# Matrix products whose moving operand and accumulator are walked in two halves by turns

## The chip, the cores and the metric

The kernel runs on one core of a Trainium2 chip. The metric is the device time of one execution in microseconds (us), and less is better. An engine is named as in the profile: PE is TensorE, which multiplies matrices (PEld is its loading of stationary operands), DVE is VectorE, ACT is ScalarE, POOL is GpSimd, and SP issues the transfers.

## The reference

A decoder trunk of two layers over 256 tokens of width 2048. What matters here are its large products, all in float32:

```
for l in range(DEPTH):                      # DEPTH = 2
    h = rms_norm(x, attn_norm_w[l])
    proj = h @ w_in[l]                      # 2048 -> 4624 columns
    ...                                     # sliding-window attention and a Mamba-2 mixer
    mixed = concatenate([attn, ssm], -1) @ w_out[l]     # 2048 -> 2048
    x = x + mixed
    h = rms_norm(x, ffn_norm_w[l])
    ff = (silu(h @ w_gate[l]) * (h @ w_up[l])) @ w_down[l]   # 2048 -> 5632 -> 2048
    x = x + ff
```

## The kernel before

**How a product is made.** Every float32 operand is split into a high part and a low part of a shorter float format that PE multiplies in one pass (`w_hi` and `w_lo` of a weight, `h_hi`/`h_lo`, `m_hi`/`m_lo` and `f_hi`/`f_lo` of an activation). A product is the sum of three: high by high, low by high, high by low.

**Pairs.** Weights come in pieces of 256 rows by 512 columns, 512 KB each, called pairs. SP issues a transfer for a pair into one of four slots of `raw`, ACT casts it to the high part (line 822), DVE subtracts to get the low part (line 1063), and PE uses both. Semaphores tie these together: ACT and DVE run three pairs ahead of PE (`LEAD = 3`), and ACT may write a slot of the high part only when PE has used the pair that was in it (`pair_used`). PE waits for `lo_split` ahead of each pair.

**Two forms of product.** For the input projection (`w_in`, nine groups of 512 columns), the output projection (`w_out`, four groups, n = 0 to 3) and the down projection (`w_down`, four groups), `products` holds 128 tokens of the activation stationary and moves 512 weight columns: 12 matmuls of 128x512 in each pair (line 500). The output is a whole PSUM bank of 512 float32 values. For gate and up (11 chunks c of 512 columns each, first the gate's eight pairs and then the up's eight), `products_turned` holds 128 weight columns stationary and moves the 256 tokens of the activation: 24 matmuls of 128x256 in each pair (line 673). Its output is half a bank, `ps[:, bank + m // 2, m % 2 * TOK:(m % 2 + 1) * TOK]`. One group is eight pairs, and adds into one pair of banks over its 96 or 192 matmuls. The banks alternate between two pairs from group to group.

**What sets the order.** It is written out by hand. PE's program runs through the pairs in order, with small matmuls of attention, mixer and transposes put behind given pairs. In the output groups n = 1 to 3 the only other PE work is `turn_x`, eight transposes behind the second pair (line 509), and in the up groups c = 1 to 3 there is none. When a group is done, DVE reads its banks: `add_mixed` for an output group, `form_ff` for an up group, in plain column order.

**Where operands lie.** `w_hi`, `w_lo`, `w_hi_s`, `w_lo_s` hold a row of 512 columns (2 KB of a partition) for each slot and each of two row blocks. `h_hi` and `h_lo` hold 256 tokens (1 KB) for each of 16 row blocks. The moving operand is one such row, read from its first value to its last.

Of the kernel before, what the change touches and what calls it, by code (L numbers as in the profile page):

```python
# [26 lines left out]
P = 128  # L27
# [6 lines left out]
RING = 4  # L34
# [5 lines left out]
def hybrid_decoder(nc, x, attn_norm_w, w_in, q_norm_w, k_norm_w, sinks, conv_w, conv_b, dt_bias, a_log,  # L40
# [3 lines left out]
    TOK = T * P  # L44
# [11 lines left out]
    PPG = KT // 2  # L56
# [27 lines left out]
    def bank_of(layer, idx):  # L84

        return 2 * ((layer * GROUPS_ALL + idx) % 2)
# [4 lines left out]
    def out_bank(layer, n):  # L91
        return bank_of(layer, G_IN + n)

    def gate_bank(layer, c):
        return bank_of(layer, G_IN + DCH + 2 * c)

    def up_bank(layer, c):
        return bank_of(layer, G_IN + DCH + 2 * c + 1)
# [12 lines left out]
    with ctx:  # L111
# [6 lines left out]
        ps = ctx.enter_context(nc.psum_tensor("ps", [P, 8, N], F32))  # L118
# [77 lines left out]
        m_hi = f_hi = nc.alloc_sbuf_tensor_at("f_hi", [P, FT, TOK], F32R, offset=at_hi)  # L196
        m_lo = f_lo = nc.alloc_sbuf_tensor_at("f_lo", [P, FT, TOK], F32R, offset=at_lo)
# [293 lines left out]

        @block.tensor
        def _(pe):
            def products(slot, pair, rows, bank, lhs_hi, lhs_lo, first, last):

                pe.wait_ge(lo_split, pair + (1 + RING))
                for k in range(2):
                    for lhs, w in ((lhs_hi, w_hi), (lhs_lo, w_hi), (lhs_hi, w_lo)):
                        for t in range(T):
                            done = nc.tensor.matmul(ps[:, bank + t, :], lhs[:, rows + k, t * P:(t + 1) * P],  # L500
                                                    w[:, slot, k, :],
                                                    start=(first and k == 0 and w is w_hi and lhs is lhs_hi),
                                                    stop=(last and k == 1 and w is w_lo))
                done.then_inc(pair_used, 1)
# [13 lines left out]
            def turn_x(layer, norm, n):  # L518

                if norm == 1:  # L520
                    pe.wait_ge(mixed_added, layer * DCH + (n + 1))
                elif layer == 0:
                    pe.wait_ge(x_landed[n], 16)
                else:
                    pe.wait_ge(down_added, (layer - 1) * DCH + (n + 1))
                if n >= 2:
                    pe.wait_ge(h_lo_ready, layer * 16 + (norm * 8 + 2 * (n - 1)))
                turned(4 + 2 * (n % 2), chunk_tiles(lambda t: xr[:, t, n * N:(n + 1) * N]), xT_psum, 2)
# [109 lines left out]
            def turn_p(layer, a):  # L638
                pe.wait_ge(p_scaled, layer * 8 + (a + 1))
                if a:  # L640
                    pe.wait_ge(ma_lo, layer * 8 + a)
                turned(4, [(half * N + i * P, sc[:, a % 2, half, i * P:(i + 1) * P])
                           for half in range(2) for i in range(3)], pT_psum)

            def weigh_v(layer, a):


                pe.wait_ge(pT_act, layer * 8 + (a + 1))
                pe.wait_ge(pT_dve, layer * 8 + (a + 1))
                j = 2 * a // Q_PER_KV  # L650
                for keys in range(T):
                    for half in range(2):
                        last = nc.tensor.matmul(ps[half * HEAD:(half + 1) * HEAD, 4, keys * P:TOK], vtok[:, keys, j, :],  # L653
                                                pT[:, half, keys * TOK:TOK + keys * P], start=(keys == 0),
                                                stop=(keys == T - 1))
                last.then_inc(pv_psum, 1)

            def turn_g(layer, z):
                pe.wait_ge(g_normed, layer * 4 + 2 * (z + 1))
                if z == 0:  # L660
                    pe.wait_ge(sc_ready, layer * 8 + 8)
                else:
                    pe.wait_ge(mg_lo, layer * 4 + 2)
                turned(6, chunk_tiles(lambda t: ys[:, t, z * N:(z + 1) * N]), gT_psum, 2)

            def products_turned(slot, pair, rows, bank, first, last):


                pe.wait_ge(lo_split, pair + (1 + RING))
                for k in range(2):  # L670
                    for m in range(CT):
                        for h, w in ((h_hi, w_hi_s), (h_lo, w_hi_s), (h_hi, w_lo_s)):
                            done = nc.tensor.matmul(ps[:, bank + m // 2, m % 2 * TOK:(m % 2 + 1) * TOK],  # L673
                                                    w[:, slot, k, m * P:(m + 1) * P], h[:, rows + k, :],
                                                    start=(first and k == 0 and w is w_hi_s and h is h_hi and m % 2 == 0),
                                                    stop=(last and k == 1 and w is w_lo_s), skip_group_check=True)
                done.then_inc(pair_used, 1)

            def spread_rs(layer):
                pe.wait_ge(rs_ready, layer * 2 + 2)  # L680
                for t in range(T):
                    last = nc.tensor.transpose(ps[:, 6, t * P:(t + 1) * P], rs[:, t:t + 1].broadcast_to([P, P]),
                                               ident[:, :])
                last.then_inc(rsb_psum, 1)
# [9 lines left out]
            for layer in range(DEPTH):  # L694
                base = layer * PAIRS
# [6 lines left out]
                for g in range(G_IN):  # L702
# [6 lines left out]
                    for q in range(PPG):  # L709
                        p = g * PPG + q  # L710
# [32 lines left out]
                for n in range(DCH):  # L743
                    if n < 2:
                        pe.wait_ge(act_evac, layer * G_IN + (G_IN - 1 + n))
                    else:
                        pe.wait_ge(mixed_added, layer * DCH + (n - 1))
                    for q, r in enumerate(OUT_ROWS):
                        p = P_OUT + n * PPG + q
                        if n == 0 and r < 8:  # L750
                            pe.wait_ge(ma_lo, layer * 8 + (r + 2))
                        if n == 0 and r >= 8:
                            pe.wait_ge(mg_lo, layer * 4 + (r // 2 - 3))
                        products(q % RING, base + p, r, out_bank(layer, n), m_hi, m_lo, q == 0, q == PPG - 1)
                        if p == 72:
                            weigh_v(layer, 6)
                            turn_g(layer, 0)
                        if p == 73:
                            turn_p(layer, 7)
                        if p == 74:  # L760
                            weigh_v(layer, 7)
                        if p == 76:
                            turn_g(layer, 1)
                        if n and q == 1:
                            if n == 1:
                                pe.wait_ge(mg_lo, layer * 4 + 4)
                                pe.wait_ge(ma_lo, layer * 8 + 8)
                            turn_x(layer, 1, n - 1)

                for c in range(FCH):  # L770
                    if c == 0:
                        pe.wait_ge(mixed_added, layer * DCH + DCH - 1)
                    else:
                        pe.wait_ge(gate_scaled, layer * FCH + c)
                    for q in range(PPG):
                        if c == 0:
                            pe.wait_ge(h_lo_ready, layer * 16 + (8 + q + 1))
                        products_turned(q % RING, base + (P_FF + c * PER_FF + q), 2 * q, gate_bank(layer, c),
                                        q == 0, q == PPG - 1)
                        if c == 0 and q == 1:  # L780
                            turn_x(layer, 1, DCH - 1)
                    if c == 0:
                        pe.wait_ge(mixed_added, layer * DCH + DCH)
                    else:
                        pe.wait_ge(ff_ready, layer * FCH + c)
                    for q in range(PPG):
                        products_turned(q % RING, base + (P_FF + c * PER_FF + PPG + q), 2 * q, up_bank(layer, c),
                                        q == 0, q == PPG - 1)
                        if c == 0 and q == 0:
                            spread_rs(layer)  # L790

# [570 lines left out]
```

## Time and profile before

| | |
|---|---|
| Time before, median of 2 runs | 2150.84 us (2150.8 to 2150.88) |
| The profiled execution's own time | 2150.81 us |
| Its span in the profile | 2149.1 us |
| Mean granted TensorE clock | 0.998 |
| PE busy | 2134.1 us, 99% of the span |
| PEld busy | 1925.5 us, 90% |
| DVE busy | 1210.0 us, 56% |
| ACT busy | 1005.5 us, 47% |
| POOL busy | 113.3 us, 5% |
| Read from memory | 388.43 MB |

The span runs from the first to the last recorded instruction; the execution's own time is 1.7 us more. PE's matmuls overlap in the records, since each is listed until its result is out: the time that one takes of PE is the distance from its start to the start of the next, and is read best from the chain of work, where a run of matmuls is one row with its count and its length.

### The profile page before, as it was taken

To read this page: it belongs to the slowest core of one execution; us is meant where nothing else is said; L and a number is where in the kernel's file an instruction comes from. 1 tells how busy PE (TensorE), PEld (TensorE's weight loads), DVE (VectorE), ACT (ScalarE), POOL (GpSimd) and SP (SyncE) were. 2 spreads that over 40 slices of the span, in tenths; PEclk is the share of its full clock that TensorE was granted. 3 is DMA by queue.
4 is the path that set the end of the run, shared out by engine and by line. 5 is a ranking of instruction groups with operands and counts; after the bars stand their busy time and mean duration, and the time that the engine had idled before them with its cause. 6 is when DMAs were issued, how large, how long until landed. Compare 5 with 4: busy or idle time off the path is not lost.

```text
span 2149.1 us, 32917 instructions
## 1 busy us (share of the span) xinstructions
PE 2134.1 (99%) x14098; PEld 1925.5 (90%) x14106; DVE 1210.0 (56%) x1376; ACT 1005.5 (47%) x1314; POOL 113.3 (5%) x156
## 2 busy tenths in 40 slices
PE   9999999999999999999999999999999999999999
PEld 7888788999999999888888877899999999998887
DVE  5866765555555555544467677555555555554443
ACT  5555654444444444434445557444444444443332
POOL 2023110000000000000000222000000000000000
PEclk9999999999999999999999999999999999999999
DMA  7654456666666666566656544566666666666664
GB/s 220 177 167 126 129 177 179 198 195 196 191 194 195 196 192 193 188 196 192 189 166 183 159 121 135 187 187 190 194 196 195 192 194 195 195 193 202 205 200 133
DMA packets 202881, 392.67 MB, mean 183 GB/s; under 512 B 12224, under 2 KB 12592, under 8 KB 202736
## 3 DMA queue, kind: packets, MB, share of 16 engines
q1 hardware_dynamic: 201952, 388.67, 60.5%
q0 software_dynamic: 784, 1.90, 0.4%
q8 instruction: 111, 1.82, 0.3%
q14 instruction: 34, 0.28, 0.0%
HBM read 388.43 MB, written 2.10 MB: 182 GB/s over the span
## 4 chain that ended last, share of the span: by engine, by line
PE 96%; ACT 2%; DVE 1%; issue 0%; POOL 0%; SPq 0%; DMA 0%; DVEq 0%; ACTq 0%
PE ps L500 46%; PE ps L673 45%; PE ps L509 2%; PE ps L602 1%; ACT sc L924 0%; PE ps L653 0%; ACT w_hi L822 0%; PE ps L551 0%; PE ps L634 0%; PE ps L633 0%; ACT stage L876 0%; ACT stage L940 0%; ACT L876 0%; POOL ys L467 0%; DVE sc L1198 0%
## 5 line engine op out<-in xcount | busy, mean ns | idle before, releaser
L673 PE MATMUL ps<-h_hi,w_hi_s 128*128 128x256 f32 x2816 | 778.3, 276 | 0.0
L673 PE MATMUL ps<-h_lo,w_hi_s 128*128 128x256 f32 x2816 | 777.9, 276 | 0.0
L673 PE MATMUL ps<-h_hi,w_lo_s 128*128 128x256 f32 x2816 | 777.9, 276 | 0.0
L1063 DVE TENSOR_TENSOR w_lo<-raw,w_hi 128x1024 fp32r<-128x1024 f32 x384 | 474.7, 1240 | 372.8 <-ACT w_hi L822 371.4
L1063 DVE TENSOR_TENSOR w_lo_s<-raw,w_hi_s 128x1024 fp32r<-128x1024 f32 x352 | 431.0, 1225 | 437.4 <-ACT w_hi_s L822 437.4
L822 ACT CAST w_hi_s<-raw 128x1024 fp32r<-128x1024 f32 x352 | 369.5, 1050 | 527.5 <-PE ps L673 512.0
L822 ACT CAST w_hi<-raw 128x1024 fp32r<-128x1024 f32 x384 | 403.2, 1051 | 426.1 <-PE ps L500 407.3
L673 PEld LDWEIGHTS ps<-h_hi,w_hi_s 128*128 128x128 f32 x2816 | 529.0, 188 | 0.1
L673 PEld LDWEIGHTS ps<-h_lo,w_hi_s 128*128 128x128 f32 x2816 | 528.7, 188 | 0.1
L673 PEld LDWEIGHTS ps<-h_hi,w_lo_s 128*128 128x128 f32 x2816 | 528.5, 188 | 0.0
L500 PE MATMUL ps<-w_hi,f_hi 128*128 128x512 f32 x960 | 297.4, 391 | 0.0
L500 PE MATMUL ps<-w_hi,f_lo 128*128 128x512 f32 x960 | 295.8, 389 | 0.0
L500 PE MATMUL ps<-w_lo,f_hi 128*128 128x512 f32 x960 | 295.8, 389 | 0.0
L500 PEld LDWEIGHTS ps<-w_lo,f_hi 128*128 128x128 f32 x960 | 180.2, 188 | 37.9
L500 PEld LDWEIGHTS ps<-w_hi,f_lo 128*128 128x128 f32 x960 | 180.2, 188 | 37.6
L500 PEld LDWEIGHTS ps<-w_hi,f_hi 128*128 128x128 f32 x960 | 178.6, 188 | 36.2 <-issue 0.3
L500 PE MATMUL ps<-w_hi,h_hi 128*128 128x512 f32 x576 | 188.0, 407 | 0.0
L500 PE MATMUL ps<-w_hi,h_lo 128*128 128x512 f32 x576 | 178.6, 391 | 0.0
L500 PE MATMUL ps<-w_lo,h_hi 128*128 128x512 f32 x576 | 178.0, 390 | 0.0
L500 PEld LDWEIGHTS ps<-w_hi,h_lo 128*128 128x128 f32 x576 | 108.4, 188 | 23.6
L500 PEld LDWEIGHTS ps<-w_lo,h_hi 128*128 128x128 f32 x576 | 108.4, 188 | 23.5
L500 PEld LDWEIGHTS ps<-w_hi,h_hi 128*128 128x128 f32 x576 | 103.6, 189 | 22.8 <-issue 5.0
(189 smaller groups left out, 984.0 us busy)
## 6 DMA issues: line engine op xcount, KB each, us to landing
raw<-in_w_gate_dram SPq DMA_DIRECT2D x176, 512.0 KB, 3.7
raw<-in_w_up_dram SPq DMA_DIRECT2D x176, 512.0 KB, 3.7
raw<-in_w_down_dram SPq DMA_DIRECT2D x176, 512.0 KB, 4.7
raw<-in_w_in_dram SPq DMA_DIRECT2D x144, 512.0 KB, 3.6
raw<-in_w_out_dram SPq DMA_DIRECT2D x64, 512.0 KB, 4.7
out_dram<-xr SPq DMA_DIRECT2D x4, 512.0 KB, 5.8
xr<-in_x_dram POOLq DMA_DIRECT2D x3, 512.0 KB, 6.2
xr<-in_x_dram SPq DMA_DIRECT2D x1, 512.0 KB, 4.4
```

What stands on the lines that cost most here:

```text
L500: done = nc.tensor.matmul(ps[:, bank + t, :], lhs[:, rows + k, t * P:(t + 1) * P], w[:, slot, k, :], start=(first and k == 0 and w is w_hi ...
L509: done = nc.tensor.transpose(ps[0:src.shape[1], bank + at // N, at % N:at % N + src.shape[0]], src, ident[0:src.shape[0], 0:src.shape[0]])
L602: nc.tensor.matmul(ps[:, 7, 2 * P + k * HEAD:2 * P + (k + 1) * HEAD], decay[:, u % 2, k, :], xdt[:, u % 2, k * HEAD:(k + 1) * HEAD], start ...
L673: done = nc.tensor.matmul(ps[:, bank + m // 2, m % 2 * TOK:(m % 2 + 1) * TOK], w[:, slot, k, m * P:(m + 1) * P], h[:, rows + k, :], start= ...
L822: nc.scalar.copy(split_buffers(pair % PAIRS)[0][:, slot, :, :], raw[:, slot, :, :]).then_inc(hi_split, 1)
L1063: v_.tensor_tensor(lo[:, slot, :, :], raw[:, slot, :, :], hi[:, slot, :, :].bitcast(F32), ALU.subtract).then_inc(lo_split, 1)
```

## The change

`products` and `products_turned` get a further argument, `piece`. Where it is not zero, the moving operand and the output in PSUM are both viewed through `woven`: the row of columns is cut into two halves, and the walk takes `piece` columns of the first half, `piece` of the second, `piece` of the first again, and so on. Both operands are viewed alike, so that each column's result still goes to its own place. The stationary operand, the number of matmuls, their order, their waits and all other engines' programs are as before.

The pieces are 4, 16 and 64 columns (16, 64 and 256 bytes) in the output groups n = 1, 2, 3 and again in the up groups c = 1, 2, 3, in both layers. All other groups have piece 0, which leaves the operands as they were. In an output group the two halves are 256 columns (1 KB) apart, in an up group 128 columns (512 bytes).

```diff
+            def woven(v, piece):
+
+                return v.rearrange("p (a b c) -> p b a c", a=2, c=piece) if piece else v
+
-            def products(slot, pair, rows, bank, lhs_hi, lhs_lo, first, last):
+            def products(slot, pair, rows, bank, lhs_hi, lhs_lo, first, last, piece=0):
...
-                            done = nc.tensor.matmul(ps[:, bank + t, :], lhs[:, rows + k, t * P:(t + 1) * P],
-                                                    w[:, slot, k, :],
+                            done = nc.tensor.matmul(woven(ps[:, bank + t, :], piece),
+                                                    lhs[:, rows + k, t * P:(t + 1) * P], woven(w[:, slot, k, :], piece),
...
-            def products_turned(slot, pair, rows, bank, first, last):
+            def products_turned(slot, pair, rows, bank, first, last, piece=0):
...
-                            done = nc.tensor.matmul(ps[:, bank + m // 2, m % 2 * TOK:(m % 2 + 1) * TOK],
-                                                    w[:, slot, k, m * P:(m + 1) * P], h[:, rows + k, :],
+                            done = nc.tensor.matmul(woven(ps[:, bank + m // 2, m % 2 * TOK:(m % 2 + 1) * TOK], piece),
+                                                    w[:, slot, k, m * P:(m + 1) * P], woven(h[:, rows + k, :], piece),
...
-                        products(q % RING, base + p, r, out_bank(layer, n), m_hi, m_lo, q == 0, q == PPG - 1)
+                        products(q % RING, base + p, r, out_bank(layer, n), m_hi, m_lo, q == 0, q == PPG - 1,
+                                 (0, 4, 16, 64)[n])
...
-                                        q == 0, q == PPG - 1)
+                                        q == 0, q == PPG - 1, (0, 4, 16, 64)[c] if c < 4 else 0)
```

On PE, where the output group n = 1 ends and n = 2 begins in the first layer, the program had these rows (a line, an output and its inputs, the output's shape, how many alike in a row; `f_hi` and `m_hi` are two names of one buffer):

```order
L500 MATMUL ps<-w_hi,f_hi 128x512 x2
L500 MATMUL ps<-w_hi,f_lo 128x512 x2
L500 MATMUL ps<-w_lo,f_hi 128x512 x2
L500 MATMUL ps<-w_hi,f_hi 128x512 x2
L500 MATMUL ps<-w_hi,f_lo 128x512 x2
L500 MATMUL ps<-w_lo,f_hi 128x512 x2
L500 MATMUL ps<-w_hi,f_hi 128x512 x2
```

At the same place it now has these:

```order
L504 MATMUL ps<-w_hi,f_hi 128x64x2x4 x2
L504 MATMUL ps<-w_hi,f_lo 128x64x2x4 x2
L504 MATMUL ps<-w_lo,f_hi 128x64x2x4 x2
L504 MATMUL ps<-w_hi,f_hi 128x16x2x16 x2
L504 MATMUL ps<-w_hi,f_lo 128x16x2x16 x2
L504 MATMUL ps<-w_lo,f_hi 128x16x2x16 x2
L504 MATMUL ps<-w_hi,f_hi 128x16x2x16 x2
```

The same instructions stand in the same order; 512 columns in a row have become 64 turns of two pieces of 4, and 16 turns of two pieces of 16. Where the up group c = 1 begins in the first layer, PE's program had these rows:

```order
L673 MATMUL ps<-h_lo,w_hi_s 128x256
L673 MATMUL ps<-h_hi,w_lo_s 128x256
L673 MATMUL ps<-h_hi,w_hi_s 128x256
L673 MATMUL ps<-h_lo,w_hi_s 128x256
L673 MATMUL ps<-h_hi,w_lo_s 128x256
```

and now has these:

```order
L677 MATMUL ps<-h_lo,w_hi_s 128x256
L677 MATMUL ps<-h_hi,w_lo_s 128x256
L677 MATMUL ps<-h_hi,w_hi_s 128x32x2x4
L677 MATMUL ps<-h_lo,w_hi_s 128x32x2x4
L677 MATMUL ps<-h_hi,w_lo_s 128x32x2x4
```

Here too nothing moved; 256 columns have become 32 turns of two pieces of 4.

## Rows read from the trace of the kernel before

**Rows 1.** The page: span, busy shares, then clock and transfers in 40 slices.

```profile
span 2149.1 us, 32917 instructions
...
PE 2134.1 (99%) x14098; PEld 1925.5 (90%) x14106; DVE 1210.0 (56%) x1376; ACT 1005.5 (47%) x1314; POOL 113.3 (5%) x156
...
PEclk9999999999999999999999999999999999999999
DMA  7654456666666666566656544566666666666664
```

**Rows 2.** The page: the chain that ended last, by engine and by line.

```profile
PE 96%; ACT 2%; DVE 1%; issue 0%; POOL 0%; SPq 0%; DMA 0%; DVEq 0%; ACTq 0%
PE ps L500 46%; PE ps L673 45%; PE ps L509 2%; PE ps L602 1%; ACT sc L924 0%; PE ps L653 0%; ACT w_hi L822 0%; PE ps L551 0%; PE ps L634 0%; PE ps L633 0%; ACT stage L876 0%; ACT stage L940 0%; ACT L876 0%; POOL ys L467 0%; DVE sc L1198 0%
```

**Rows 3.** The chain in order of time: start us, length us, what, how many.

```profile
296.81 21.81 PE ps L500 x96
319.49 21.78 PE ps L500 x96
342.15 16.36 PE ps L500 x72
358.51 5.66 PE ps L673 x48
365.04 19.79 PE ps L673 x168
385.05 454.26 PE ps L673 x4008
...
1385.28 21.78 PE ps L500 x96
```

**Rows 4.** Windows of one output and one up group: busy by engine, clock, DMA share.

```profile
core 0: us, PE busy (x) PEld busy (x) DVE busy (x) ACT busy (x) POOL busy (x), PEclk, DMA share, GB/s
319.49:341.27 21.78, 21.78 (x98) 17.97 (x98) 12.66 (x14) 10.79 (x16) 0.00 (x0) 1.00 0.60 186
424.80:446.50 21.70, 21.70 (x194) 21.70 (x193) 10.88 (x10) 9.47 (x9) 0.00 (x0) 1.00 0.67 194
```

**Rows 5.** The page's groups: casts and subtractions, and what their engines waited for.

```profile
L1063 DVE TENSOR_TENSOR w_lo<-raw,w_hi 128x1024 fp32r<-128x1024 f32 x384 | 474.7, 1240 | 372.8 <-ACT w_hi L822 371.4
...
L822 ACT CAST w_hi_s<-raw 128x1024 fp32r<-128x1024 f32 x352 | 369.5, 1050 | 527.5 <-PE ps L673 512.0
```

**Rows 6.** Line 500 by form: ns least/median/most, first and last start, shape.

```profile
L500 PE MATMUL ps<-w_hi,f_hi x960: 387/389/504, 263.6 to 2143.2; 128*128 128x512 f32 x192
...
L500 PE MATMUL ps<-w_lo,f_hi x960: 387/389/398, 264.6 to 2144.1; 128*128 128x512 f32 x192
...
L500 PE MATMUL ps<-w_hi,h_hi x576: 387/389/793, 12.8 to 1327.7; 128*128 128x512 f32 x192
```

**Rows 7.** DVE instructions on 128x256 values, plain and in pieces.

```profile
L1184 DVE TENSOR_TENSOR ys<-ps,dx 128x256 f32<-128x256 f32 x8 | 3.4, 425 | 4.7 <-PE ps L607 4.7
...
L1187 DVE TENSOR_TENSOR ys<-ps,ecum 128x256 f32<-128x256 f32 x8 | 3.4, 424 | 0.3
...
L1087 DVE TENSOR_TENSOR wdt_s<-wdt,wdt_s 128x256 fp32r<-128x256 f32 x2 | 0.8, 414 | 0.0
```

**Rows 8.** The chain in the first scan of the mixer, 140 to 150 us.

```profile
142.25 0.49 PE ps L607 x2
142.73 2.73 PE ps L500 x12
```

## The prediction, made before the changed kernel was run

> **What bounds the kernel now.** I read the page first. PE is busy for 99% of the span, and the clock granted to it is at its upper level, 2.4 GHz, in all 40 slices [rows 1]. The chain that ended last is PE's for 96% of the span, nearly all of it on the two lines that the change edits, 46% on line 500 and 45% on line 673 [rows 2]. The reader is to see there that PE is the bound and not only busy: what the chain follows back is PE waiting for PE.
>
> Next I read the chain in order of time, since a matmul's recorded length says nothing of its price. An output group is 96 matmuls in 21.78 us, 226.9 ns for 512 columns. The long stretch of gate and up is 4008 matmuls in 454.26 us, 113.3 ns for 256 columns [rows 3]. Both come to 0.443 ns a column. At 2.4 GHz a column would be 0.417 ns, so 256 columns carry 6.7 ns, or 16 clock steps, beyond one step a column, and 512 carry 13.6 ns, twice as much. The excess goes with the columns and not with the instructions: about one step in 16. I have no row that says what it is, and it comes back below.
>
> Last I read who waits. In the two kinds of group that the change touches the other engines are far from full: DVE is busy for 12.66 of 21.78 us and 10.88 of 21.70 us, ACT less, and the DMA engines 0.60 and 0.67 [rows 4]. The casts of line 822 waited 512.0 us in all for line 673 of PE, and the subtractions of line 1063 waited for the casts [rows 5]. So the feeders wait for PE. If PE takes longer in a woven group, the feeders wait longer and the time goes one to one into the span. If PE takes a few per cent less, the feeders still keep up: a pair costs ACT 1.05 us and DVE 1.24 us [rows 5] against 2.72 us of PE (24 by 113.3 ns, 12 by 226.9 ns).
>
> **What the change touches.** Nothing is added, removed or moved: the same instructions stand in the same order on every engine, with the same waits. What is left is the price of a woven matmul against a plain one. In each layer, each of the three pieces has one output group, 96 matmuls of 512 columns or 49,152 columns, and one up group, 192 of 256 columns, again 49,152. For two layers that is 196,608 columns at each piece, by 0.443 ns 87.1 us, and for three pieces 589,824 columns and 261.3 us, 12% of the span. The change can move only these 261.3 us.
>
> No matmul of the trace of before moves an operand in pieces, so the price has to be bounded.
>
> From below: a woven walk could lose the excess step in 16. That is 6.7 ns in each of 1152 matmuls of 256 columns and 13.6 ns in each of 576 of 512 columns, 7.7 + 7.8 = 15.5 us less. No row shows PE faster than one step a column, so this is the floor.
>
> From above: the slowest column rate of a full-width matmul in the trace is that of line 607, whose product in plain float32 is two recorded passes of 256 columns in 0.49 us [rows 8], 0.957 ns a column, 2.16 times the price of the matmuls behind it. If every woven column went at that rate, it would cost 0.514 ns more, by 589,824 columns 303 us.
>
> Between these I take zero, for three reasons. First, every piece is a whole number of 16-byte blocks and starts on one, even the smallest (4 values of 4 bytes), so that whatever is fetched in blocks of up to 16 bytes is fetched as often as before. Second, where the trace does show walks in pieces, on DVE, they cost nothing. Line 1187 writes four heads of 64 columns with a scale for each, 424 ns against 425 ns for the plain line 1184, and line 1087 writes pieces of 16 columns that lie 32 apart, in 414 ns [rows 7]. That is another engine at a lower rate per column, so it is a hint and no proof. Third, PE does not seem to care where its operands lie: line 500 has a median of 389 ns for each pairing of weights and activations, though these lie at quite different places [rows 6]. A walk between addresses 1 KB or 512 bytes apart meets nothing in these rows that would be dear. The sum is then 0 us on the profiled execution's own 2150.81 us (its span of 2149.1 and 1.7 around it), which is 0.03 us off the median of the runs, so 2151.
>
> A rule speaks against zero. The Trainium skill, in "PSUM — Partial Sum Buffer", section "Specifications (TRN2)", gives PSUM lines of 8 bytes and says that any non-contiguous access pattern slows matmuls significantly. No row here shows an output in pieces. Read as it stands the rule would slow all three pieces. Read by its lines, two float32 values each, it would touch none, as every piece fills whole lines.
>
> **The rivals.**
>
> *A step is lost at each jump.* The generator of addresses might lose a clock step whenever it leaves one half for the other. Place: every woven matmul, at every piece. A matmul of 512 columns has 128, 32 or 8 pieces and one of 256 has 64, 16 or 4, so the two layers have 49,152 pieces of 4, 12,288 of 16 and 3,072 of 64, together 64,512. At one step of 0.417 ns each that is 26.9 us, of which 20.5 lie at pieces of 4, and the time is 2178. At two steps it is 53.8 us and 2205. It passes 2% (43 us) from 0.67 ns a piece. If the excess step in 16 that the rows show is itself the price of beginning a 64-byte block, only pieces of 4 pay more, one step in 4 in place of one in 16: 36,864 further steps, 15.4 us, 2166. For it speaks that such an excess exists and goes with the columns. Against it speaks that DVE shows none, and that an address can be worked out ahead.
>
> *The pieces of 4 run at half rate.* This is the rival on the other side. Place: the output group n = 1 and the up group c = 1 of each layer. If 16 bytes in a row are too few to keep a 4-byte stream at one column a step, the 196,608 columns of this piece go at the 0.957 ns of line 607, and cost 101 us more: 2252. It decides (passes 2%) from 0.22 ns more a column, half as much again as now. For it: PE does have such a slower rate. Against it: nothing in the rows ties that rate to addresses.
>
> *All pieces run at half rate.* As a mechanism of this kernel: an output that is not one run of columns is written at half rate, whatever the pieces' size. Then all 589,824 columns pay 0.514 ns, 303 us, and the time is 2454. It is what the rule of the PSUM page would do if it holds for every pattern with a gap.
>
> *The excess goes away.* If the excess is a clash between successive blocks of one run, taking turns between halves could spare it: 15.5 us less, 2135.
>
> *The change doesn't do what it says.* The instructions do have the new shapes, and both operands are turned alike, so there is no such case left but that the walk costs nothing, which is the forecast.
>
> **How the numbers follow.** No change, within 5 us: 0.56. A loss at each jump: 0.20, of which 0.04 is beyond 2%. Pieces of 4 at half rate: 0.09. All at half rate: 0.07. The excess gone: 0.08. The time is that of the first, 2151. The range must leave out no more than 2 in 10: from 2135, where the excess is gone, to 2205, where a jump costs two steps. It leaves out the two cases of half rate and a little of the jump's tail, 0.18 in all. The likeliest case's own range is 2146 to 2156. A measurement of this kernel can tell about 2%, 43 us, from no change. Slower by more than that are 0.04 + 0.09 + 0.07 = 0.20. Faster by more than that would need more than the 15.5 us that there are to gain, 0.01. Within 2% is the rest, 0.79.
>
> **What would show it right or wrong.** Of the changed kernel I would read the chain in order of time. Right: 96 matmuls in 21.8 us in each of the output groups n = 1, 2 and 3, 192 in 21.8 us in each up group, and no edge between plain and woven stretches. A loss at each jump shows as a ladder: at one step each, 226.9 ns becomes 280 at pieces of 4, 240 at 16 and 230 at 64, and 113.3 ns becomes 140, 120 and 115. Half rate shows as 490 and 245 ns, at pieces of 4 or at all. If output groups and up groups differ at one piece, the distance of the halves or the place in the bank matters, which I have priced at nothing. A fall of the granted clock in the woven groups would be a cost that none of these sums has.

## The result, and the profile after

| | before | changed |
|---|---|---|
| Time, median of 2 runs | 2150.84 us | 2192.98 us (2192.86 to 2193.1) |
| Ratio to before | | 1.0196, interval 1.0179 to 1.0212 |
| Profiled execution, span | 2149.1 us | 2191.1 us |
| Mean granted clock | 0.998 | 0.998 |
| PE busy | 2134.1 us | 2176.7 us |
| DVE busy, ACT busy | 1210.0, 1005.5 us | 1209.2, 1005.3 us |

The kernel became slower by 42 us, all of it on PE. The other engines work as long as before. These lines of the page answer to [rows 1], [rows 2] and [rows 5] (line 504 is what was 500, 677 what was 673, 827 what was 822):

```profile
span 2191.1 us, 32917 instructions
...
PE 2176.7 (99%) x14098; PEld 1961.5 (90%) x14106; DVE 1209.2 (55%) x1376; ACT 1005.3 (46%) x1314; POOL 113.2 (5%) x156
...
PEclk9999999999999999999999999999999999999999
...
PE 96%; ACT 2%; DVE 1%; issue 0%; POOL 0%; SPq 0%; DMA 0%; DVEq 0%; ACTq 0%
...
L827 ACT CAST w_hi_s<-raw 128x1024 fp32r<-128x1024 f32 x352 | 369.0, 1049 | 562.2 <-PE ps L677 546.8
```

The clock is granted in full, the chain is PE's as before, and the casts wait 546.8 us for PE in place of 512.0: PE is the bound and has become slower. The chain in order of time answers to [rows 3]; its columns are start, length, what, how many:

```profile
280.84 14.22 PE ps L504 x60
...
295.94 23.77 PE ps L504 x96
...
320.58 22.75 PE ps L504 x96
...
344.20 16.36 PE ps L504 x72
...
367.09 19.79 PE ps L677 x168
...
387.10 471.78 PE ps L677 x4008
...
1475.38 471.78 PE ps L677 x4008
1947.16 239.40 PE ps L504 x1056
```

Each row of `x96` holds the last 72 matmuls of one output group and the first 24 of the next, since the transposes stand behind the second pair. The last row, 72 of the group with pieces of 64, is at 227.2 ns, as before (16.36 us). So the one before is 72 at pieces of 16 and 24 at the plain price: (22.75 - 5.45) / 72 = 240.3 ns. The one before that gives (23.77 - 5.77) / 72 = 250.0 ns at pieces of 4. Against before the four rows are longer by 0.60, 1.96, 0.97 and 0 us, 3.5 us a layer (the first row was 13.62 us for its 60).

The long row is where the time went: 471.78 us against 454.26 us, 17.5 us in each layer. 2 x (3.5 + 17.5) = 42 us, the whole difference. But the woven up groups are only 576 of its 4008 matmuls. The windows show where it is longer, by the number of matmuls in each (columns as in [rows 4]; the first count is PE's). The changed kernel:

```profile
390.00:420.00 30.00, 30.00 (x267) 30.00 (x266) 16.60 (x14) 13.66 (x14) 0.00 (x0) 1.00 0.67 194
430.00:445.00 15.00, 15.00 (x121) 15.00 (x120) 5.95 (x6) 5.62 (x6) 0.00 (x0) 1.00 0.61 179
475.00:490.00 15.00, 15.00 (x127) 15.00 (x127) 6.71 (x7) 6.47 (x7) 0.00 (x0) 1.00 0.66 184
...
560.00:600.00 40.00, 40.00 (x342) 40.00 (x341) 20.57 (x18) 17.16 (x17) 0.00 (x0) 1.00 0.64 185
```

The kernel before, at the same places and once more near the start of gate and up:

```profile
390.00:420.00 30.00, 30.00 (x267) 30.00 (x266) 15.84 (x14) 12.61 (x12) 0.00 (x0) 1.00 0.68 198
430.00:445.00 15.00, 15.00 (x135) 15.00 (x134) 7.11 (x6) 5.25 (x6) 0.00 (x0) 1.00 0.69 204
...
560.00:600.00 40.00, 40.00 (x355) 40.00 (x354) 20.67 (x18) 16.05 (x16) 0.00 (x0) 1.00 0.69 197
366.00:381.00 15.00, 15.00 (x129) 15.00 (x129) 8.12 (x10) 7.62 (x11) 4.45 (x8) 1.00 0.78 212
```

From 430 us on is the up group with pieces of 4, from 475 us that with pieces of 16. At 560 us nothing is woven, the matmuls are the same as before letter for letter, and still only 342 of them fit where 355 did. I worked out the distance from start to start over the whole stretch of the first layer (the second repeats it), from the starts of single matmuls. Each figure is the mean over its stretch; the expectations below call the 117.8 of this table 117.7, which is the middle value of three matmuls in a row:

```
what                                  before     changed
c = 0, after the eight transposes     117.8 ns   117.8 ns
c = 0 up, c = 1 gate                  113.3      113.3
c = 1 up, pieces of 4                 113.3      126.7
c = 2 gate                            113.3      113.3
c = 2 up, pieces of 16                113.3      120.1
c = 3 gate                            113.3      117.8
c = 3 up, pieces of 64                113.3      117.8
c = 4 to 10, gate and up, plain       113.3      117.8
```

Two things are new. The woven groups pay a price of their own, 192 x 13.4 ns and 192 x 6.7 ns, 3.9 us a layer. And behind the group with pieces of 16, PE stays in a slower rhythm of weight load and matmul, 4.45 ns a matmul, for the 3072 matmuls that are left of gate and up: 13.7 us a layer. Of these 3072 only the 192 with pieces of 64 were edited. The sum is 17.5 us, the whole of it.

The first line of the table matters most: the slower rhythm was in the kernel before too. It stands in [rows 3], 168 matmuls in 19.79 us, and I did not divide it. The records of line 673 of the kernel before, by form (ns least/median/most), in that stretch:

```profile
L673 PE MATMUL ps<-h_hi,w_lo_s x43: 281/281/281, 365.8 to 380.7; 128*128 128x256 f32 x43
L673 PEld LDWEIGHTS ps<-h_hi,w_hi_s x43: 192/192/192, 365.8 to 380.7; 128*128 128x128 f32 x43
```

and of the changed kernel far behind the woven groups:

```profile
L677 PEld LDWEIGHTS ps<-h_hi,w_lo_s x114: 187/188/188, 559.9 to 599.8; 128*128 128x128 f32 x114
L677 PE MATMUL ps<-h_hi,w_lo_s x114: 281/281/282, 560.0 to 600.0; 128*128 128x256 f32 x114
L677 PEld LDWEIGHTS ps<-h_hi,w_hi_s x114: 192/192/193, 560.0 to 600.0; 128*128 128x128 f32 x114
```

It is the same fingerprint: a matmul recorded at 281 ns, and one of the three weight loads, that of `w_hi_s` behind `w_lo_s`, at 192 ns where the other two have 188. In the quick rhythm of the kernel before, from 560 to 600 us, a matmul is recorded at 276 ns and this load at 188 too:

```profile
L673 PE MATMUL ps<-h_hi,w_lo_s x118: 276/276/276, 559.9 to 599.7; 128*128 128x256 f32 x118
L673 PEld LDWEIGHTS ps<-h_hi,w_hi_s x118: 187/188/188, 559.9 to 599.7; 128*128 128x128 f32 x118
```

### The profile page after: what moved, and what is told of

It is laid out like the page before. It is cut to its first block, busy times and chain, and to the rows that moved or that the text cites. A ratio compares the mean times of both kernels' runs of the same rounds, so it can differ in the third digit from the quotient of the medians.

```text
span 2191.1 us, 32917 instructions
## 1 busy us (share of the span) xinstructions
PE 2176.7 (99%) x14098; PEld 1961.5 (90%) x14106; DVE 1209.2 (55%) x1376; ACT 1005.3 (46%) x1314; POOL 113.2 (5%) x156
## 4 chain that ended last, share of the span: by engine, by line
PE 96%; ACT 2%; DVE 1%; issue 0%; POOL 0%; SPq 0%; DMA 0%; DVEq 0%; ACTq 0%
PE ps L504 46%; PE ps L677 45%; PE ps L513 2%; PE ps L606 1%; PE ps L657 0%; ACT sc L929 0%; ACT w_hi L827 0%; PE ps L555 0%; PE ps L638 0%; PE ps L637 0%; ACT stage L881 0%; ACT stage L945 0%; ACT L881 0%; POOL ys L467 0%; DVE sc L1203 0%
## 5 line engine op out<-in xcount | busy, mean ns | idle before, releaser
L677 PE MATMUL ps<-h_hi,w_hi_s 128*128 128x256 f32 x2816 | 791.7, 281 | 0.0
L677 PE MATMUL ps<-h_hi,w_lo_s 128*128 128x256 f32 x2816 | 791.4, 281 | 0.0
L677 PE MATMUL ps<-h_lo,w_hi_s 128*128 128x256 f32 x2816 | 791.4, 281 | 0.0
L827 ACT CAST w_hi_s<-raw 128x1024 fp32r<-128x1024 f32 x352 | 369.0, 1049 | 562.2 <-PE ps L677 546.8
L677 PEld LDWEIGHTS ps<-h_hi,w_hi_s 128*128 128x128 f32 x2816 | 538.6, 191 | 0.1
## 6 DMA issues: line engine op xcount, KB each, us to landing
raw<-in_w_gate_dram SPq DMA_DIRECT2D x176, 512.0 KB, 3.6
raw<-in_w_up_dram SPq DMA_DIRECT2D x176, 512.0 KB, 3.6
raw<-in_w_down_dram SPq DMA_DIRECT2D x176, 512.0 KB, 4.3
raw<-in_w_in_dram SPq DMA_DIRECT2D x144, 512.0 KB, 3.6
raw<-in_w_out_dram SPq DMA_DIRECT2D x64, 512.0 KB, 4.0
out_dram<-xr SPq DMA_DIRECT2D x4, 512.0 KB, 5.7
xr<-in_x_dram POOLq DMA_DIRECT2D x3, 512.0 KB, 5.7
xr<-in_x_dram SPq DMA_DIRECT2D x1, 512.0 KB, 4.5
```

Source lines behind the costliest of these rows:

```text
L677: done = nc.tensor.matmul(woven(ps[:, bank + m // 2, m % 2 * TOK:(m % 2 + 1) * TOK], piece), w[:, slot, k, m * P:(m + 1) * P], woven(h[:, ...
L827: nc.scalar.copy(split_buffers(pair % PAIRS)[0][:, slot, :, :], raw[:, slot, :, :]).then_inc(hi_split, 1)
```

## The experiments

The theory after this reading: a woven read costs clock steps in its own group, and it can leave PE's stream of weight loads and matmuls in a slower standing rhythm. Rivals are the write side, the pieces of 64, the feeders' traffic, and the number of jumps alone. `OUT_PIECE` and `UP_PIECE` in the diffs give a piece for a (layer, group); what is not listed is plain. Three of the experiments were run several times (`a1_no_up16` and `c1_after_reset` 4 times, `c2_before_reset` 11 times) and have an interval; each of the others was run once, so that its time stands for little by itself, and it is read by its rows.

### One group undone: a1_no_up16

```diff
-                                        q == 0, q == PPG - 1, (0, 4, 16, 64)[c] if c < 4 else 0)
+                                        q == 0, q == PPG - 1, UP_PIECE.get((layer, c), 0))
...
+            UP_PIECE = {(0, 1): 4, (0, 3): 64, (1, 1): 4, (1, 3): 64}
```

> The changed kernel with one thing undone: the up group c = 2 (pieces of 16) is plain again in both layers; every other woven group stays. Theory (a loss at each jump, and a slower state of PE that the pieces of 16 in an up group set off and that lasts to the end of gate and up): the unchanged gate and up matmuls behind c = 3 are back at 113.3 ns in place of 117.7, and the time falls from 2193 to about 2193 - 2 x (14.0 + 1.3) = 2162 us. Rival (the slower state comes from the pieces of 64 in c = 3, or from having woven groups at all): the stretch from the gate of c = 4 on stays at 117.7 ns, and the time falls by 2 x 1.3 us or so only, to about 2190.

Measured: 2162.59 us, ratio to before 1.0053 (1.0036 to 1.007). Its chain has, in either layer,

```profile
387.08 456.83 PE ps L680 x4008
...
1460.53 456.83 PE ps L680 x4008
```

456.83 us is 2.6 us above before, which is the group of 4 alone. Everything plain in these rows is at 113.3 ns. Undoing one group of 192 matmuls in a layer gives back 30 us of the 42: the pieces of 16 in an up group carry the lasting rhythm, and those of 64 do not.

### One group alone: a2_up16_alone

```diff
+            UP_PIECE = {(0, 2): 16, (1, 8): 16}
```

> One part alone: only one up group in each layer is woven, with pieces of 16: c = 2 in the first layer, c = 8 in the second. Theory (pieces of 16 in an up group set off a slower state that lasts): 113.3 ns until the woven group, 120.0 in it, 117.7 from there to the end of gate and up; 15.4 us more in the first layer (16 groups behind it of 192 matmuls at 4.4 ns, 13.5, and the group's own 1.3), 4.7 us in the second (4 groups behind it, 3.4, and 1.3). About 2169 to 2171. Rival (the state needs the pieces of 4 ahead of it, or depends on the time that has gone by): no slow stretch behind either group, 2153 to 2154.

Measured: 2172.12 us. The two long rows:

```profile
385.10 469.21 PE ps L680 x4008
...
1467.42 458.97 PE ps L680 x4008
```

15.0 and 4.7 us above 454.26. (The parts of the expectation for the first layer, 13.5 and 1.3, add up to 14.8 and not to its 15.4.) The price of one woven group is set by how much of gate and up comes behind it. No other woven group is needed, and the time that has gone by is not what decides.

### Sizes in the output groups: a3_out_ladder

```diff
+            OUT_PIECE = {(0, 1): 2, (0, 2): 8, (0, 3): 32, (1, 1): 4, (1, 2): 128, (1, 3): 64}
```

> Only output groups are woven: pieces of 2, 8 and 32 in n = 1, 2, 3 of the first layer, 4, 128 and 64 in the second. All up groups are plain. Theory (about one clock step for each piece, hidden where pieces are long enough): from 250 ns at 4 and 240.3 at 16, pieces of 8 cost about 245 to 250 ns a matmul and 32 about 227 to 234; 128 and 64 cost nothing, 226.7; pieces of 2 cost 280 or more. No slow stretch in gate and up. About 2156 to 2162. Rival (output groups also set off a slower state in gate and up): gate and up at 117.7 ns in a layer, 18 us more each.

Measured: 2184.66 us, far above what I expected. By the same working as above, a matmul of 512 columns takes 328 ns at pieces of 2, 250 at 4, 243 at 8, 237 at 32 and 227 at 64 and 128; the changed kernel has 240 at 16. I had put 32 at 227 to 234, and 8 at 245 to 250. The rows of pieces of 2 (72 of them, with 24 at 8) and of 32:

```profile
299.31 29.47 PE ps L507 x96
...
353.73 17.04 PE ps L507 x72
```

The rest is a surprise in the two long rows:

```profile
397.31 472.06 PE ps L680 x4008
...
1484.70 454.26 PE ps L680 x4008
```

In the first layer no up group is woven, and yet all of gate and up is at 117.8 ns. The start of gate is slow in the kernel before as well, but here line 682's pair of transposes, behind which it turns quick there, does not end it. The two layers differ only in the pieces of their woven output groups, 2, 8 and 32 against 4, 128 and 64. So output groups can decide the rhythm of gate and up too. That is the rival of this experiment, in one layer of the two. Which of the three sizes does it, this run does not show; 32 stands last, and stands last again in the one other layer of which the same is true (`c4_more_parts`, second layer).

### Read or write: a4_one_side and b3_up_one_side

The woven view is used for only one operand of each matmul (`"m"` the moving one, `"o"` the accumulator):

```diff
+            OUT_PIECE = {(0, 1): (4, 'm'), (0, 2): (16, 'm'), (0, 3): (64, 'm'),
+                         (1, 1): (4, 'o'), (1, 2): (16, 'o'), (1, 3): (64, 'o')}
```

> Only output groups are woven, and only one operand of each (so the columns of these sums land in other places than they should): in the first layer the moving operand alone, in the second the accumulator alone, with pieces of 4, 16, 64 in n = 1, 2, 3. Theory R (the read of the moving operand pays): the first layer has 250, 240 and 227 ns, the second 226.7 throughout. Theory W (the write to the accumulator pays, as a rule on its lines would have it): the other way round. Both together pay if each has a share. About 2154.4 if one side pays all.

Measured: 2154.53 us. Moving operand alone, first layer:

```profile
280.92 14.19 PE ps L507 x60
...
295.98 23.77 PE ps L507 x96
...
320.62 22.75 PE ps L507 x96
```

Accumulator alone, second layer:

```profile
1351.81 13.62 PE ps L507 x60
...
1366.31 21.81 PE ps L507 x96
...
1388.99 21.78 PE ps L507 x96
```

The first three rows are those of the changed kernel, the second three those of the kernel before. The same was done for the up group of c = 2:

```diff
+            UP_PIECE = {(0, 2): (16, 'm'), (1, 2): (16, 'o')}
```

> One up group woven in each layer (c = 2, pieces of 16) with only one operand of each: the moving operand alone in the first layer, the accumulator alone in the second (columns of the sum land in other places than they should). Theory (all of it is on the side of the read): first layer 120.0 ns in the group and 117.7 behind it, second layer 113.3 throughout; about 2150.8 + 15.3 = 2166. Rival (the write sets off the state): the second layer slow behind the group, the first not.

Measured: 2167.33 us.

```profile
385.06 469.21 PE ps L680 x4008
...
1467.38 454.26 PE ps L680 x4008
```

Both the price in the group and the lasting rhythm are on the side of the read. A write that jumps between halves of a bank costs nothing at pieces of 4, 16 or 64 in an output group, nor at 16 in an up group.

### Where the weights lie: b1_offsets_0_32 and c3_offsets_96_128

The plain kernel with one up group woven (c = 2, pieces of 16), and other places for the split weights, one in each layer:

```diff
+        turned_bufs = [(nc.alloc_sbuf_tensor_at(f"w_hi_s{l}", [P, RING, 2, N], F32R, offset=at_w + off),
+                        nc.alloc_sbuf_tensor_at(f"w_lo_s{l}", [P, RING, 2, N], F32R, offset=at_w + w_size + off))
+                       for l, off in enumerate(OFFSETS)]
...
+OFFSETS = (0, 32)
```

> The kernel before, with one up group woven (c = 2, pieces of 16, in both layers), and the split weights of gate and up put elsewhere: their buffers begin 0 bytes (first layer) or 32 bytes (second layer) behind the start of their region, where before it was 64. Theory C (the slower state is a clash of two streams that PE reads at once, the weights being loaded and the moving operand, and depends on how the two lie to each other): the plain matmuls ahead of c = 2 are no longer at 113.3 ns in at least one layer, or the state behind c = 2 has another price than 4.4 ns. Theory M (the state is a mode of PE's own reading of the moving operand, whatever the weights' place): 113.3 ns ahead, 120.0 in the group and 117.7 behind it in both layers, 2150.8 + 2 x 15.3, about 2181.

> The kernel before, one up group woven (c = 2, pieces of 16, in both layers), and the split weights of gate and up 96 bytes (first layer) and 128 bytes (second layer) behind the start of their region; 0 gave 120.0 ns throughout, 32 gave 118.3 with 120.0 in the group, 64 gives 113.3 and 117.7. Theory (a clash between the weights being loaded and the moving operand that depends on their addresses modulo 128 bytes): 128 is as 0, 120.0 throughout, and 96 lies between 0 and 64 as 32 does, near 118. Rival (the further apart the better, or a longer period): 128 at 113.3 or less. If some offset gives less than 113.3 ns, the kernel before is not at its best.

Measured: 2198.65 and 2198.31 us. Windows of `b1_offsets_0_32` ahead of and behind the woven group, with offset 0:

```profile
391.00:421.00 30.00, 30.00 (x252) 30.00 (x252) 14.52 (x12) 12.17 (x12) 0.00 (x0) 1.00 0.62 183
...
560.00:600.00 40.00, 40.00 (x336) 40.00 (x335) 20.24 (x18) 16.78 (x16) 0.00 (x0) 1.00 0.65 184
```

From start to start, in ns, means over the stretch (the row of 64 is the first layer of `a2_up16_alone`):

```
offset     ahead of the group   in it (pieces of 16)   behind it
0          120.0                120.0                  120.0
32         118.3                120.0                  118.3
64         113.3                120.1                  117.8
96         118.7                120.0                  120.0
128        118.7                120.0                  118.7
```

The plain matmul's price depends on where the weights being loaded lie, though the moving operand has not moved (theory C of the first expectation). The records of offset 0 have the fingerprint too, but in all three loads where the slow rhythm of offset 64 has it in one; this is the load that has 188 ns there:

```profile
L683 PEld LDWEIGHTS ps<-h_hi,w_lo_s x112: 192/192/192, 559.9 to 599.9; 128*128 128x128 f32 x112
```

That the excess is a clash of the loads with the moving reads is my reading of this, and fits it; no run shows the clash itself. At offset 0 weaving by 16 costs nothing, as its 120.0 ns is paid already. My rule for the addresses fell: behind `turn_x` 128 is at 118.7 ns and not, as 0, at 120.0, so that the offset modulo 128 bytes does not fix the rate. Nor does the offset alone. At 32 the distance changes with the place of the matmul in its pair, from 115.7 to 122.7 ns, in the same way pair after pair. At 128 the first 48 matmuls of gate took 5.77 us, 120.2 ns each, and at 96 the rate went from 118.7 to 120.0 for good behind the woven group. The rival, 113.3 or less at 128, fell as well. 64, which the kernel before has, is the best of the five.

### Does a break end it: b2_breaks and c1_after_reset

Eight plain matmuls of the identity as a break, behind c = 2 woven by 16:

```diff
+                        if (layer, c, q) in BREAKS:
+                            for _ in range(8):
+                                nc.tensor.matmul(ps[:, 5, 0:P], ident[:, :], ident[:, :], start=True, stop=True)
...
+BREAKS = ((0, 3, 0), (1, 5, 0))
```

> One up group woven in each layer (c = 2, pieces of 16), and eight small matmuls of the identity into an unused bank put in as a break: ahead of the up group of c = 3 in the first layer, ahead of that of c = 5 in the second. Theory (the slower state is a standing lag between weight loads and matmuls that lasts only as long as nothing else comes between): behind the break the matmuls are back at 113.3 ns; slow are then 192 matmuls in the first layer and 5 x 192 in the second, 0.8 and 4.2 us, and with the groups' own 1.3 us each and the breaks' about 0.9 us each about 2160. Rival (a state that a short break doesn't end): 117.7 ns to the end of gate and up in both layers, about 2183.

Measured: 2184.54 us; the rows behind the two breaks are at 117.8 ns a matmul:

```profile
517.14 339.20 PE ps L681 x2880
...
1690.09 248.75 PE ps L681 x2112
```

The rival holds: being interrupted is not enough, at least not by these eight. Then the changed kernel with all its woven groups and, ahead of the gate of c = 3, two small transposes like those of line 682:

```diff
+            def two_small():
+                for t in range(T):
+                    nc.tensor.transpose(ps[:, 5, t * P:(t + 1) * P], ident[:, 0:1].broadcast_to([P, P]), ident[:, :])
...
+                    if c == 3:
+                        two_small()
```

> The changed kernel, all its woven groups kept, with two small transposes into an unused bank put in ahead of the gate of c = 3, with one column of the identity spread out as the stationary operand. They are like the two of line 682, behind which the trace of before goes from 117.7 ns a matmul to 113.3 in c = 0. Theory (the lasting 4.4 ns is a state that the woven matmuls leave behind and that such a pair of transposes ends): 113.3 ns in all plain groups from c = 3 on, 2 x 3072 x 4.4 ns = 27 us less than the changed kernel and 0.45 us for the transposes: about 2166 us. Rival (nothing but the first switch to the quick state in c = 0 is special, as the eight matmuls of the identity did not end it either): 117.7 ns stays, about 2193.5.

Measured: 2166.81 us, ratio to before 1.007 (1.0055 to 1.0085).

```profile
498.29 348.17 PE ps L680 x3072
...
1573.16 348.17 PE ps L680 x3072
```

348.17 / 3072 = 113.3 ns: the pair ends the slow rhythm here, and 26 of the 42 us are gone with four small instructions. So the 27 us of the lasting rhythm are no cost of the work itself. The break and the pair differ in kind, in number (8 and 2) and in place (ahead of an up and of a gate group), and no run tells which of these counts. But it is no cure. `a3_out_ladder` and `c4_more_parts` pass line 682's pair of transposes with the slow rhythm unbroken.

### Which sizes set it off: b4_up_sizes

```diff
+            UP_PIECE = {(0, 1): 64, (0, 3): 8, (0, 5): 32, (0, 7): 2,
+                        (1, 1): 16, (1, 3): 4, (1, 5): 64, (1, 7): 32, (1, 9): 8}
```

> Up groups woven one by one, with plain gate groups between: first layer pieces of 64, 8, 32, 2 in c = 1, 3, 5, 7; second layer 16, 4, 64, 32, 8 in c = 1, 3, 5, 7, 9. Theory (a lag that each kind of walk leaves in its own way): 64 sets nothing off and costs nothing from the quick state; 16 sets off the slow state; 4 ends it, so that the gate of c = 4 in the second layer is back at 113.3 ns. In the groups themselves 4 is at 126.7, 8 between 120 and 127, 32 between 113 and 120, 2 above 140. Rival (once slow, slow to the end of gate and up): 117.7 ns from c = 2 on in the second layer, whatever follows.

Measured: 2176.67 us. From start to start, in the order of time:

```
layer   piece   in the group   plain groups behind it
1st     64      113.3          113.3
1st     8       123.3          113.3
1st     32      118.8          117.8
1st     2       168.1          113.3
2nd     16      120.1          117.8
2nd     4       126.7          113.3
2nd     64      113.3          113.3
2nd     32      118.8          117.8
2nd     8       120.1          113.3
```

Entered from the quick rhythm, pieces of 16 and 32 leave the slow one behind. 4 and 8 leave the quick one from either (4 from the quick one in the changed kernel), and 2 did so from the slow one. 64 leaves what it finds. That is why in the changed kernel the gate of c = 2 is quick, behind pieces of 4, and all from c = 3 on slow. 8 has two prices in its own group, 123.3 entered from the quick rhythm and 120.1 from the slow one.

### Number of jumps or their distance: c4_more_parts

```diff
-                return v.rearrange("p (a b c) -> p b a c", a=2, c=piece) if piece else v
+                return v.rearrange("p (a b c) -> p b a c", a=parts, c=piece) if piece else v
...
+            OUT_PIECE = {(0, 1): (4, 4), (0, 2): (4, 16), (0, 3): (4, 64), (1, 1): (8, 4), (1, 2): (8, 16), (1, 3): (8, 32)}
```

> Only output groups are woven, but the row is cut into four quarters (first layer, jumps of 512 bytes) or eight eighths (second layer, jumps of 256 bytes) that are walked by turns in place of two halves (1024 bytes): pieces of 4, 16, 64 in the first layer, 4, 16, 32 in the second. Theory J (the price hangs on the piece alone, on how often the walk jumps): 250, 240, 227 ns, and 250, 240, 237. Theory D (it hangs on the distance of the jump too, through the place in memory of two reads that follow each other): other figures in at least one layer. By J about 2150.8 + 3.6 + 4.5 = 2159.

Measured: 2179.34 us. The rows of the woven output groups, read as above (quarters in the first two, then eighths), and the first 48 matmuls of gate in the second layer:

```profile
295.84 24.86 PE ps L507 x96
...
321.57 22.13 PE ps L507 x96
...
1367.77 25.75 PE ps L507 x96
...
1394.39 22.90 PE ps L507 x96
...
1418.17 17.04 PE ps L507 x72
1435.21 5.47 PE ps L680 x48
```

In ns for 512 columns, beside the halves of the changed kernel and of `a3_out_ladder`:

```
piece   halves (1024 bytes)   quarters (512)   eighths (256)
4       250                   268              278
16      240                   232              239
32      237                   -                237
64      227                   227              -
```

The walk jumps equally often at each piece, and the prices differ, so the number of jumps does not fix them (theory D). At pieces of 4 nearer parts are dearer, and at 16 quarters are the cheapest. Distance and number of parts changed together, and the runs do not part them. The second layer, with pieces of 32 in its last output group, again has gate and up in the slow rhythm, 472.06 us for 4008. Its first 48 matmuls of gate took only 5.47 us against 5.66 in the kernel before: 113.3 ns apart from the first few. The slow rhythm begins there behind the eight transposes of `turn_x` (168 in 19.79 us), which are thus one more thing behind which it can begin.

### The kernel before, mended: c2_before_reset

```diff
+                        if c == 0 and q == 2:
+                            two_small()
```

> The kernel before, no woven group, with the same two small transposes put in behind the third gate pair of c = 0 in both layers. In the trace of before, the 168 matmuls that follow the eight transposes there take 117.8 ns each and go to 113.3 only behind line 682. Theory (the pair of transposes ends the slow state wherever it stands): 144 matmuls in each layer at 4.4 ns less, 1.3 us, less 0.45 us for the transposes: 0.8 us below the kernel before, 2150.0. Rival (something of line 682's place ends the slow state): 0.45 us more, 2151.3.

Measured: 2150.1 us, ratio 0.9996 (0.9987 to 1.0005), a difference that the times don't show. The profile does:

```profile
368.25 16.34 PE ps L680 x144
384.81 454.27 PE ps L680 x4008
```

144 matmuls at 113.5 ns where before they were at 117.8, and a span of 2148.4 against 2149.1 us. It is worth keeping only as a sign that the slow start of gate and the rhythm behind the pieces of 16 are the same one: the same pair ends both.

## Why the prediction missed its likeliest time and kept its range

The time was forecast at 2151 and came out at 2193. The range (2135 to 2205) held it, but it reached that far for the rival of the jumps, whose sum was for something else. The change of 1.96% lies just within the 2% that had most of the chance; its interval, 1.79% to 2.12%, reaches over it. That both held is luck, as 27 of the 42 us came from an effect that the prediction did not have.

- **What bounds the kernel** held. PE is the chain, the feeders wait for it, the clock stays, and PE's loss goes one to one into the span.
- **"Between these I take zero" failed.** The woven groups cost 14.8 us of their own: 2 x 3.5 in the output groups and 2 x 3.9 in the up groups. The first reason (whole 16-byte blocks) was no protection: pieces of 4 fill such blocks and cost 13.4 ns more in 256 columns. The second, by analogy with DVE, told nothing of PE, as I had said it might.
- **"PE does not seem to care where its operands lie" was wrong.** It rested on recorded lengths in one form of product [rows 6], and the other form depends on the place: 120.0 ns at offset 0, 113.3 at 64. The excess of one step in 16 was read as going with the columns; at offset 0 the same 256 columns carry 13.3 ns in place of 6.7. How far apart the halves lie, priced at nothing, counts as well, or else how many parts there are: pieces of 16 cost 240, 232 and 239 ns in halves, quarters and eighths.
- **"The change can move only these 261.3 us" was the costly error.** 27 of the 42 us lie behind the group with pieces of 16, in matmuls that cost no more by themselves, and nearly 26 of them in matmuls that were not edited (2 x 2880 by 4.45 ns). The hint stood in [rows 3]: 168 matmuls of line 673 in 19.79 us are 117.8 ns, while the 4008 behind them are 113.3. One kind of matmul at two prices in one trace means that something else than the instruction sets it. I quoted the row and took only the long one.
- **The jump rival** was right in its place, the woven matmuls, and had the right number at pieces of 16 alone: 240 ns forecast and 240.3 measured, 120 and 120.1. Its mechanism, one step for each jump whatever the rest, did not hold even there: with as many jumps, quarters took 232 ns, and at offset 0 a woven matmul took no longer than a plain one. At 4 it asked 280 and 140, measured 250.0 and 126.7; at 64 it asked 230 and 115, and nothing was paid. Its sum for all pieces was 26.9 us against 14.8. That its 2178 to 2205 contain the result is luck, as it had no lasting rhythm.
- **Half rate** did not show anywhere, and neither did the gain.
- **The rule weighed against zero**, that of the Trainium skill in "PSUM — Partial Sum Buffer", section "Specifications (TRN2)", by which any non-contiguous pattern slows matmuls significantly, did not hold for these pieces: with only the output in pieces the rows were 21.81 and 21.78 us, those of the plain kernel. The slowdown came from the moving operand.
- The Trainium skill's "SBUF — State Buffer", section "Specifications (TRN2)", says that full bandwidth needs two or more hits in each 16-byte line. Pieces of 4 have four hits in a line, go to a new line as often as one run does, and cost 250.0 ns against 226.9, so filling whole lines was not enough here.

What stays open is which hardware turns the two streams into standing rhythms. The runs show that the rhythm depends on the read side, on the weights' place, and on what PE ran just before; that it survived eight small matmuls and, in two kernels of this set, two transposes that end it elsewhere; and that at offset 64 it shows in the length of one weight load of three. They do not show why 16 and 32 leave the slow one and 4 and 8 the quick one. The offsets moved the places that ACT and DVE write as well. A share of these writes is unlikely: among the matmuls at one place in their pair, where both occur, at offsets 32, 64 (the changed kernel) and 128, the distance from start to start differs by 0.02 ns or less between those with ACT busy and those with it idle, and the same goes for DVE.

## What to carry to other kernels

Divide every long run of one matmul form by its count, at several places of the trace, and hold the prices against each other: if an identical instruction has two, find out why before you price an edit. A change to a few instructions can cost most in those behind it, so look at the unedited ones first, and undo one group at a time. In this kernel a moving operand was cheapest as one run of addresses, or in pieces of 64 columns and more, while the accumulator could be walked in pieces of 4, 16 and 64 for nothing.

## What the runs showed of the hardware that I had not expected

- Two standing rates for the same stream of float32 matmuls of 256 columns at full clock, 113.3 and 117.8 ns, held for up to 4008 matmuls, and switched by what came before.
- The place of the stationary operand changes the rate of plain matmuls: 120.0, 118.3, 113.3, 118.7 and 118.7 ns at offsets of 0, 32, 64, 96 and 128 bytes, ahead of any woven group.
- The price of a moving operand in pieces, for 512 columns in two halves: 328 ns at 2, 250 at 4, 243 at 8, 240 at 16, 237 at 32, and 227 at 64 and 128 as for one run. It is not one step for each jump: 128 jumps of 4 cost 55 clock steps, 32 of 16 cost 32, 16 of 32 cost 24, and 8 of 64 none.
